# First block's gathers by halves, routing in two halves, and eight modulation tiles moved into the ramp

**Profiler page.** One profiled execution on the slowest core, in us unless ns is written; L12 is line 12 of the kernel. 1 busy time (PEld: TensorE's weight loads), 2 busy tenths in 40 slices (PEclk: granted clock), 3 DMA queues, 4 the chain that ended last, 5 costly groups with the idle time before them and its releaser, 6 DMA issues. The chain is left out here.

```text
span 2804.8 us, 24469 instructions
## 1 busy us (share of the span) xinstructions
PE 1790.1 (64%) x8425; PEld 925.6 (33%) x8425; DVE 1651.2 (59%) x4021; ACT 314.2 (11%) x840; POOL 1464.9 (52%) x1543
## 2 busy tenths in 40 slices
PE   6972385877486657446767665687847667505566
PEld 3562252543153422222325253354314333100011
DVE  3437984546885760783455886445788465585411
ACT  1310002210121000101110100221012100000000
POOL 0004555445655556555554654444666556666764
PEclk8776697789657878768788777778965879857888
DMA  6637799789989999999999998887999999999997
GB/s 253 231 136 303 290 412 375 258 330 396 408 306 384 362 375 398 374 414 412 394 415 362 368 354 319 322 322 288 412 408 332 363 359 411 372 361 375 376 371 286
DMA packets 248330, 980.65 MB, mean 350 GB/s; under 512 B 28000, under 2 KB 29680, under 8 KB 232848
## 3 DMA queue, kind: packets, MB, share of 16 engines
q0 software_dynamic: 221184, 805.40, 74.7%
q1 hardware_dynamic: 25296, 172.75, 15.8%
q10 hardware_dynamic: 1728, 0.95, 0.1%
HBM read 976.47 MB, written 2.52 MB: 349 GB/s over the span
## 5 line engine op out<-in xcount | busy, mean ns | idle before, releaser
L570 POOL DMA_INDIRECT expert<-in_experts,eidx x768 | 731.9, 953 | 862.5 <-DVE dots L1373 233.3
L1373 DVE CUSTOM_DVE_ANT_0 expert<-expert,hb 128x1024 f32<-128x1024 f32 x768 | 898.8, 1217 | 175.0 <-DMA expert<-in_experts,eidx 139.7
L570 POOL DMA_INDIRECT expert<-in_experts,eidx_t x768 | 729.6, 950 | 456.1 <-issue 196.8
L843 PE MATMUL acc<-expert,strip 128*32 128x512 f32 x3072 | 691.7, 712 | 227.8 <-DMA expert<-in_experts,eidx_t 159.1
L843 PEld LDWEIGHTS acc<-expert,strip 128*32 128x32 f32 x3072 | 133.2, 122 | 698.6 <-DMA expert<-in_experts,eidx_t 377.6
L788 PE MATMUL mmb<-hT,wt 128*128 128x128 f32 x1536 | 207.9, 297 | 48.7 <-issue 27.6
L788 PEld LDWEIGHTS mmb<-hT,wt 128*128 128x128 f32 x1536 | 197.5, 211 | 75.7 <-issue 58.0
L646 PE MATMUL mmb<-wt,hT 128*128 128x244 f32 x768 | 190.6, 410 | 35.0 <-DMA wt<-in_w_win 18.5
L626 PE MATMUL mmb<-mods,sel 128*128 128x512 f32 x224 | 142.8, 768 | 95.2 <-ACT rows L860 48.4
L646 PEld LDWEIGHTS mmb<-wt,hT 128*128 128x128 f32 x768 | 162.0, 214 | 67.6 <-issue 46.6
L1304 DVE MAX8 area<-area 128x8 f32<-128x128 f32 x96 | 23.4, 285 | 216.8 <-ACT area L860 212.1
(11 more groups left out here) (178 smaller groups left out, 1624.8 us busy)
## 6 DMA issues: line engine op xcount, KB each, us to landing
wt<-in_w_wq SPq DMA_DIRECT2D x48, 1152.0 KB
wt<-in_w_mod SPq DMA_DIRECT2D x48, 1024.0 KB
wt<-in_w_win SPq DMA_DIRECT2D x32, 976.0 KB
wt<-in_w_wout SPq DMA_DIRECT2D x24, 1024.0 KB
expert<-in_experts,eidx POOLq DMA_INDIRECT x768
expert<-in_experts,eidx_t POOLq DMA_INDIRECT x768
wt<-in_w_uq SPq DMA_DIRECT2D x6, 384.0 KB
x<-in_x_sample SPq DMA_DIRECT2D x2, 512.0 KB, 10.8
```

Of the source, the lines that this page charges most:

```text
L570: pool.indirect_dma_start(expert[:, g % RING, :], None, table, bass.IndirectOffsetOnAxis(at, 0)).then_inc(landed[g % RING], 16)
L843: m = pe.matmul(acc[32 * i:32 * i + 32, cs], strip[:, i, at:at + 32], expert[:, (g + i) % RING, cs], start=k < 4, stop=False, skip_group_c ...
L1373: v.tensor_tensor_reduce(expert[:, r, :], expert[:, r, :], hb[:], 1.0, 0.0, ALU.mult, ALU.add, dots[:, k:k + 1]).then_inc(dot_ready, 1)
```

**Starting point.**

- time, median of 3: 2781.34 us
- profiled execution: 2806.58 us, span 2804.8 us
- PE / DVE / ACT / POOL busy: 64% / 59% / 11% / 52%
- moved by DMA: 980.65 MB, mean 350 GB/s
- gathers' share of DMA time (queue q0): 74.7%
- weight tiles' queue (q1): 15.8%
- granted TensorE clock, mean: 0.77

**Computes.**

```python
mod = silu(cond) @ w_mod + b_mod                       # 6 rows of 1024 per layer and group
h = layer_norm(x) * (1 + sc1) + sh1
mix = attention(h @ w_in) @ w_out                      # differential, latent and grouped-query heads
x = layer_norm(alpha * x + g1 * mix, ln1_g, ln1_b)
h = layer_norm(x) * (1 + sc2) + sh2
s = einsum('bshcd,hckd->bshck', (h @ wq), keys)        # 8 retrieval heads, 2 halves, 128 keys each
s_top, i_top = top_k(s, 16)
best_s, best_i = top_k(s_top[..., 0, :, None] + s_top[..., 1, None, :], 16)   # 16 of 256
experts, gates = i_top pairs of best_i, softmax(best_s)                       # 128 per token
act = gelu(einsum('td,tkd->tk', h, u_tab[experts]))
ff = einsum('tk,tkd->td', gates * act, v_tab[experts])
x = layer_norm(alpha * x + g2 * ff, ln2_g, ln2_b)
```

**Change tried.** Routing (`route`, `topk`, `pick`) is cut in two halves of four heads each, in every block: the first half's scores are finished before the second half's queries begin, and the transposed indices come in two halves, `idx_t` 0 and 1, each released by its own selection. The first block's gathers go in the order 64 u, 64 v, 64 u, 64 v; their sides are, in turn, the sample's projections, the second selection with the sample's norms and keys, and the attention and routing of block S1 (over the last two quarters). The four modulation tiles (0, 5), which stood in the first block, and the four (1, 1), which stood in the second, go into the ramp, which has 20 tiles behind the first eight in place of 12. Of these, four stand between the projections, twelve in the keys and heads as before, two behind a norm step and two behind another. The first block's `h_b` (h transposed back for the dots) goes behind the second route step.

```diff
-    for n in range(WQ_T + 1):
-        out += [("route", l, s, b, n)]
-        if n >= 2:
-            out += [("topk", l, s, b, n - 2)]
-        if n - 2 == R_HEADS // 2 - 1:
-            out += [("pick", l, s, b, i) for i in (0, 1)]
-    return out + [("topk", l, s, b, R_HEADS - 1)] + [("pick", l, s, b, i) for i in (2, 3)] + [("idx_t", l, s, b, 0)]
+    def turn(half, n):
+        return [("route", l, s, b, (WQ_H + 1) * half + n)] + [("topk", l, s, b, WQ_H * half + n - 2)] * (n >= 2)
+
+    def chosen(half):
+        return [("topk", l, s, b, WQ_H * half + WQ_H - 1)] + [("pick", l, s, b, 2 * half + i) for i in (0, 1)]
+
+    for n in range(WQ_H + 1):
+        out += turn(0, n)
+    out += chosen(0) + turn(1, 0) + turn(1, 1) + [("idx_t", l, s, b, 0)]
+    for n in range(2, WQ_H + 1):
+        out += turn(1, n)
+    return out + chosen(1) + [("idx_t", l, s, b, 1)]
...
+HALVES = "u" * HALF + "v" * HALF + "u" * HALF + "v" * HALF
...
-def weave(l, b, side):
+def weave(l, b, *sides, order=BLEND):
...
     gathers_to(4)
-    for x in side:
-        out.append(x)
-        done += cost_of(x)
-        gathers_to(4 + int((2 * SLOTS - 4) * done / cost))
+    at = 4
+    for side, end in sides:
+        cost, done = sum(cost_of(x) for x in side), 0
+        for x in side:
+            out.append(x)
+            done += cost_of(x)
+            gathers_to(at + int((end - at) * done / cost))
+        at = end
     gathers_to(2 * SLOTS)
...
 def early_mod(x):
-    return x[0] == "mod" and x[1] == 0 and x[3] < 5
+    return x[0] == "mod" and (x[1] == 0 or x[3] == 1)
...
-    steps += fill(prompt[:cut], mod_steps(0, (2, 3, 4)), {"k_t": 1, "q_t": 1, "heads": 0.45})
-
-    steps += weave(0, 0, prompt[cut:] + mod_steps(0, (5,)) + win_steps(0, "S") + key_steps(0, "S") + block_steps(0, "S", 1))
-    steps += weave(0, 1, fins(0, 0) + block_steps(0, "S", 2) + mod_steps(1, (0, 1)))
+    first_idx, rest = [[x for x in prompt[cut:] if (x == ("idx_t", 0, "P", 0, 0)) == idx] for idx in (True, False)]
+    mods = mod_steps(0, (2, 3, 4, 5)) + mod_steps(1, (1,))
+    steps += fill(ramp, mods[:4], {"win": 0.6})
+    ramp = fill(prompt[:cut], mods[4:16], {"k_t": 1, "q_t": 1, "heads": 0.45})
+    for x, more in ((("ln_x", 0, "P", 0, 1), mods[16:18]), (("ln_h", 0, "P", 0, 0), mods[18:])):
+        at = ramp.index(x) + 1
+        ramp[at:at] = more
+    steps += ramp
+    sample, norms = [[x for x in win_steps(0, "S") if (x[0] == "prep") == norm] for norm in (False, True)]
+    steps += weave(0, 0, (sample[:3] + first_idx + sample[3:], HALF), (rest + norms + key_steps(0, "S"), 2 * HALF),
+                   (block_steps(0, "S", 1), 2 * SLOTS), order=HALVES)
+    steps += weave(0, 1, (fins(0, 0) + block_steps(0, "S", 2) + mod_steps(1, (0,)), 2 * SLOTS))
...
-        if i > 0:
+        if i == 0:
+            at = steps.index(("route", 0, "P", 0, 1))
+        else:
...
-                    if kind == "v" and k == 0:
-                        pool.wait_ge(t_free, at_idx[l, b] + 1)
+                    if kind == "v" and k % HALF == 0:
+                        pool.wait_ge(t_free, at_idx[l, b, k // HALF] + 1)
...
-                    pe.wait_ge(idx_ready, 2 * (3 * l + b + 1))
-                    bank = t_bank(t)
-                    for half in range(2):
-                        m = pe.transpose(bank[:, half * P:(half + 1) * P], e1_twice[:, half * P:(half + 1) * P], ident[:])
-                    m.then_inc(t_full, 1)
+                    pe.wait_ge(idx_ready, 2 * (3 * l + b) + e + 1)
+                    pe.transpose(t_bank(t)[:, 0:P], e1_twice[:, e * P:(e + 1) * P], ident[:]).then_inc(t_full, 1)
```

More of the change, by code:

```diff
@@ L45 @@
 OUT_T = 4
-WQ_T = 8
+WQ_H = 4
 MOD_T = 4
@@ L155 @@
 LEAD = HALF + 8
-BLEND = "u" * LEAD + ("vvvv" + "uuuu") * ((SLOTS - LEAD) // 4) + "v" * (SLOTS - (SLOTS - LEAD))
+BLEND = "u" * LEAD + ("vvvv" + "uuuu") * ((SLOTS - LEAD) // 4) + "v" * LEAD
+HALVES = "u" * HALF + "v" * HALF + "u" * HALF + "v" * HALF
 H_BACK = 96
-def weave(l, b, side):
+def weave(l, b, *sides, order=BLEND):
     out = []
-    cost, done = sum(cost_of(x) for x in side), 0
     count = {"u": 0, "v": 0}
@@ L168, in gathers_to @@
             at = sum(count.values())
-            kind = BLEND[at]
+            kind = order[at]
             k = count[kind]
-            run = len(BLEND[at:n]) - len(BLEND[at:n].lstrip(kind))
+            run = len(order[at:n]) - len(order[at:n].lstrip(kind))
             if kind == "v":
@@ L203, in plan @@
     steps = [("cond", 0, "", 0, 0)] + first[:2] + p[:1] + first[2:] + mod_steps(0, (0,)) + p[1:]
-    steps += win[:1] + s1[:1] + win[1:2] + s1[1:2] + win[2:5] + s1[2:] + s2[:1] + win[5:6] + s2[1:2] + win[6:9] + s2[2:] + win[9:]
+    ramp = (win[:1] + s1[:1] + win[1:2] + s1[1:2] + win[2:5] + s1[2:] + s2[:1] + win[5:6] + s2[1:2] + win[6:9] + s2[2:]
+            + win[9:])
     prompt = key_steps(0, "P") + block_steps(0, "P", 0)
     cut = prompt.index(("pick", 0, "P", 0, 1)) + 1
-    steps += fill(prompt[:cut], mod_steps(0, (2, 3, 4)), {"k_t": 1, "q_t": 1, "heads": 0.45})
@@ L209, in plan @@
-    steps += weave(0, 0, prompt[cut:] + mod_steps(0, (5,)) + win_steps(0, "S") + key_steps(0, "S") + block_steps(0, "S", 1))
-    steps += weave(0, 1, fins(0, 0) + block_steps(0, "S", 2) + mod_steps(1, (0, 1)))
-    steps += weave(0, 2, fins(0, 1) + fill(ln1_steps(1, "P", 0) + win_steps(1, "P"), mod_steps(1, (2, 3)), {"win": 1})
-                   + fill(key_steps(1, "P") + block_steps(1, "P", 0), mod_steps(1, (4, 5)),
-                          {"k_t": 1, "q_t": 1, "mix": 1, "wout": 1, "ln_x": 1}))
@@ new lines, in plan @@
+    steps += weave(0, 1, (fins(0, 0) + block_steps(0, "S", 2) + mod_steps(1, (0,)), 2 * SLOTS))
+    steps += weave(0, 2, (fins(0, 1) + fill(ln1_steps(1, "P", 0) + win_steps(1, "P"), mod_steps(1, (2, 3)), {"win": 1})
+                   + fill(key_steps(1, "P") + block_steps(1, "P", 0), mod_steps(1, (4, 5)),
+                          {"k_t": 1, "q_t": 1, "mix": 1, "wout": 1, "ln_x": 1}), 2 * SLOTS))
+    steps += weave(1, 0, (fins(0, 2) + ln1_steps(1, "S", 1) + ln1_steps(1, "S", 2) + win_steps(1, "S") + key_steps(1, "S")
+                   + block_steps(1, "S", 1), 2 * SLOTS))
@@ L218, in plan @@
+    steps += weave(1, 1, (fins(1, 0) + block_steps(1, "S", 2), 2 * SLOTS))
+    steps += weave(1, 2, (fins(1, 1), 2 * SLOTS)) + fins(1, 2)
     return with_h(steps)
@@ L272, with route_of @@
 EARLY = sum(early_mod(x) for x in MODS)
-def route_banks(e, mm):
-    return (mm + 1, mm) if e == 1 else (mm, mm + (e < WQ_T))
+def route_of(e, mm):
+    half, n = divmod(e, WQ_H + 1)
+    head = WQ_H * half + n
+    queries, scores = head if n < WQ_H else None, head - 1 if n > 0 else None
+    return queries, scores, mm + (n == 1), mm + (1 < n < WQ_H)
 def banks_used(x):
@@ L288, in banks_used @@
     if kind == "route":
-        return (e < WQ_T) + (e > 0), 0
+        return 2 - route_of(e, 0)[:2].count(None), 0
     return {"idx_t": (0, 1), "gelu": (0, 1), "cond": (0, 1), "mod": (1, 0), "row": (2, 0), "h_t": (0, 2), "win": (1, 0), "k_t": (0, 2), "q_t": (1, 2), "qm_t": (0, 1),
@@ L327, in load_plan @@
             tiles.append([("wout", l, e), i, i])
[L328 to L331, removed]
+        if kind == "route":
+            queries, scores = route_of(e, 0)[:2]
+            if scores is not None:
+                next(x for x in reversed(tiles) if x[0] == ("wq", l, scores))[2] = i
+            if queries is not None:
+                tiles.append([("wq", l, queries), i, i])
     out = []
@@ L550, in _ @@
                 if kind == "idx_t":
-                    at_idx[l, b] = t
+                    at_idx[l, b, e] = t
                 if kind not in "uv":
@@ L780, in _ @@
                         at_wq = {}
-                    at_q, at_s = route_banks(e, mm)
+                    to_ask, to_score, at_q, at_s = route_of(e, mm)
                     def queries():
@@ L790, in queries @@
                         m.then_inc(mm_full, 1)
-                        at_wq[e] = at_q, w
+                        at_wq[to_ask] = at_q, w
                     def scored():
-                        use, w = at_wq[e - 1]
+                        use, w = at_wq[to_score]
                         bank = mm_bank(at_s)
@@ L797, in scored @@
                         for i in range(2):
-                            m = pe.matmul(bank[:, i * P:(i + 1) * P], qT[:, (e - 1) % 2, i, :],
+                            m = pe.matmul(bank[:, i * P:(i + 1) * P], qT[:, to_score % 2, i, :],
                                           w[:, 2048 + i * P:2048 + (i + 1) * P], start=True, stop=True)
                         m.then_inc(mm_full, 1)
-                    if e == 1:
+                    if e % (WQ_H + 1) == 1:
                         scored()
-                    if e < WQ_T:
+                    if to_ask is not None:
                         queries()
-                    if e > 1:
+                    if e % (WQ_H + 1) > 1:
                         scored()
                 if kind == "idx_t":
```

(34 more changed lines are left out.)

**Outcome.** Slower: a run takes 0.79% more time than it did.

The kernel after takes 2801.4 us (median of 10 runs, 2792.35 to 2806.21) against 2780.42 us for the kernel before in the same series (10 runs, 2765.53 to 2785.84): ratio 1.0079, 95% interval 1.0058 to 1.0099, so 22 us (2780.42 x 0.0079) slower. The profiled execution of after took 2804.5 us. That of before took 2806.58 us and lies above all timed runs of before, so the two spans (2802.7 and 2804.8 us) don't show the difference. What follows compares stretches and waits in the traces, and lengths of the whole kernel by the ratios.

A forecast was written before the change was run, and what follows sets the result against it. The prediction took transfers to bound the kernel once the first gather is out; 46 us from the first block plus 10 from tiles, less 4 for the ramp and 7 for routing, gave 45 us less: 2736 us, 2706 to 2770.

The forecast's parts named there:

- Once the first gather is out, the transfers bound this kernel: From the first gather on, DMA transfers set the time, 415 GB/s in a good stretch; gathers are three quarters of DMA time.
- The estimate of 46 us: First block's gathers: 151 MB at 370 GB/s take 408 us in place of 454, 46 less.
- Its starting figure: First block before the change: 234 gathers out at 650 us, 256th at about 684; some 155 MB in 454 us.
- The first quarter: First u half: VectorE would serve dots alone; from 260 to 320 us 13 gathers per 30 us went where 23 fit.
- the sum: Whole kernel: 46 + 10 - 4 - 7 = 45 us gained, with nothing behind giving it back.
- The rival that was named: Five blocks' extra index waits stall v products, about 10 us each, and the third quarter wins nothing: about 2795 us; slower 0.07.
- a third quarter bound by VectorE: First block's third quarter, dots beside attention, is VectorE-bound and wins nothing; part of the case for about 2795 us.
- the 7 us that the forecast had for it: Routing cut in two in all six blocks: one more drain and two index-transpose waits per block on TensorE, costing 7 us.
- 10 us for the four that leave the second block: Four modulation tiles leave a transfer-bound stretch behind the first block: 4.2 MB, about 10 us gained.
- 4 us in the ramp: Ramp: four of eight tiles join the projections, where TensorE has no gap, at 1.07 us each, costing 4 us.

**Why the prediction was wrong.**

The forecast was 2736 us (2706 to 2770), 45 us less; measured were 2801.4 us, 21 us more than 2780.42. Main cause: the first block's gathers by halves, with their sides, cost some 22 us where they were to win 46. With the order and sides of before put back into the kernel after, and nothing else, the ratio to the kernel before was 0.9998 (0.9971 to 1.0025) in place of 1.0079 (1.0058 to 1.0099). The step that failed is the first one, that transfers bound this block: halving its bytes hardly shortened it, so there was no gain to be had. Why the new order is slower, and not just no faster, is less sure: the runs point to the places where the order changes from u to v.

**"Once the first gather is out, the transfers bound this kernel" failed for the first block.** The low rates there (313 and 206 GB/s) were read as lost time that a fuller DMA queue would give back. With rows of 2 KB in place of 4 KB in this block, 67 MB less, the kernel before needed 457.9 us from the first to the 256th gather instead of 463.8, and the whole kernel's ratio was 0.9977 (0.9942 to 1.0013). At half the bytes and nearly the same length, the transfers can't be what sets it. What does was not measured by a run; what is left is the rest of the block, the sample's projections, norms, attention and routing, which TensorE, VectorE and ScalarE take in one fixed order between the dots and products (TensorE was busy 292 us and VectorE 295 us of the 457.9, so neither is full, which leaves the order and its waits). The estimate of 46 us divided bytes by a rate, 151 MB by 370 GB/s, and that was the term to fail. Its starting figure was off too: 234 gathers were counted out at 650 us and the 256th was put at 684 us; the trace has 227, and the 256th at 695.0 us.

**The first quarter went as told, and it did not matter.** 42 gathers went out from 260 to 320 us instead of 26, and the 65th gather came at 321 us, 24 us sooner than before. But those gathers ran ahead of the work, not the work itself. The sample's projections ended at 358 us in place of 427, and yet the multiplication that makes the sample's latent queries, the start of its attention, began at 471.58 us against 466.17 us before. TensorE's timelines, before and after:

```profile
466.17 2.77 PE L685 MATMUL mmb<-wt,area 128*128 128x384 f32 x4
...
471.58 1.46 PE L712 MATMUL mmb<-wt,area 128*128 128x384 f32 x4
```

It stands behind the products of 64 v tiles in TensorE's order, where it stood behind 24, and these stand behind the border from u to v.

**The borders were not in the sum.** A v tile can't be used before all 64 dots of its half are made and their gelu is through ScalarE and TensorE. Before, 8 more u gathers stood behind the first half, and then v and u in turn, so that dots went on freeing buffers. By halves only v tiles follow: 15 fill the ring and GpSimd stops. In the kernel after it waited 24.59 us at the first border, 5.45 and 6.46 us behind it, and 15.36 us at the last. At the first the dots were done in time; the tanh waited 21 us in ScalarE's order behind the copies of the eight projections that the change had packed into this quarter. These projections were themselves held up, by slow stretches of TensorE whose cause is not known (last section).

The kernels with their waits, in the order of their times (the waits and the last column from one trace each):

| kernel | ratio | wait at the first border, us | at the last border, us | first gather to latent queries, us |
|---|---|---|---|---|
| order of before put back into the kernel after | 0.9998 | 7.24, at the 83rd gather | 12.22, at the 208th | 231.4 |
| three projections moved behind the first border | 1.0039 | 15.33 | 16.50 | 238.0 |
| the kernel after | 1.0079 | 24.59 | 15.36 | 238.9 |
| u and v mixed from the 97th to the 160th gather | 1.0106 | 24.06 | 14.30 | 244.3 |
| second selection put into the first quarter as well | 1.0189 | 42.55 | 15.90 | 267.8 |

The time rises with the first wait (the third and fourth kernels, 24.59 and 24.06 us, can't be told apart), and with the start of the attention. That the borders are the cause is argued from this, not shown. All neighbours in the table but the last two overlap in their intervals. The edits that changed the first wait, 15.33 and 42.55 us, moved side work as well. The last border stood in all four kernels that are slower, and none removed it alone, so how the loss divides between the two is open. And the traces don't show where the 22 us are: in the kernel after the latent queries come only 7 us later than with the old order put back, in traces of kernels with the old order that start spans 224.7 to 235.8 us, the two blocks are as long (475.7 and 473.9 us), and GpSimd's waits over the whole block add up to the same (232 and 231 us). Only for the last kernel does the trace show what the ratio says: 29 us later than in the kernel after, and 31 us slower.

**The rival that was named was the wrong one.** It put the loss on stalls at the extra index transposes, 10 us in each of five blocks, and on a third quarter bound by VectorE. Its 2795 us lies near the 2801.4 measured, by luck: the cut routing alone measured 1.0022 (0.9992 to 1.0051), 6 us in all six blocks, which is about the 7 us that the forecast had for it, and mixing u and v across the second and third quarter won nothing. A later theory, that the second selection came too late (406 us in place of 312), fell too: put back to its early place, in the first quarter, the kernel became 31 us slower than the kernel after.

**The tiles went as forecast.** Alone they measured 0.9958 (0.9929 to 0.9987), 12 us, where the forecast had 10 us for the four that leave the second block, less 4 us in the ramp. The first gather came at 232.70 us in the kernel after (233.68 before), so the ramp took eight tiles without getting visibly longer; first gathers lie between 219.0 and 236.4 us in the nine traces, so 1 us says little. In the first block the four tiles that left it were worth nothing that can be seen: its window was 464.6 us with them gone and 463.8 without the change. The gain appears in the second block, where four tiles are gone.

**What to carry to other kernels.**

A low DMA rate in a stretch is not proof that the stretch gets shorter when the rate rises: halve the bytes of that stretch alone and see whether its length moves, before dividing bytes by a rate. Where a ring of buffers is shared by tiles that different engines free, look at each point where the kind of tile changes: if the new kind can't be freed until a chain through in-order engines is done, the ring fills and the queue stops, for as long as the side work that stands ahead of that chain. The old order, which keeps tiles that can be freed in the mix across such a point, had shorter waits there (7.24 us in place of 24.59); moving three projections out of the way of the chain cut the first from 24.59 to 15.33 us. And where the traces of two kernels don't show a difference that their timed runs do, say so before naming a wait as the cause.

**What the runs showed that was not expected.**

In the first u half of the kernel after, TensorE takes the sample's projections, with no wait that the profile shows, at a crawl. Its timeline:

```profile
240.25 10.05 PE L673 MATMUL mmb<-wt,hT 128*128 128x244 f32 x48
...
262.91 0.56 PE L673 MATMUL mmb<-wt,hT 128*128 128x244 f32 x1 [2.24 <-issue]
265.71 0.56 PE L673 MATMUL mmb<-wt,hT 128*128 128x244 f32 x1 [2.24 <-issue]
268.51 0.56 PE L673 MATMUL mmb<-wt,hT 128*128 128x244 f32 x1 [2.24 <-issue]
...
343.72 13.95 PE L673 MATMUL mmb<-wt,hT 128*128 128x244 f32 x57 [0.84 <-issue]
```

48 of these go through in 10.05 us, then they come one in 2.80 us, later one in 1.4 or 2.1 us, and from 343.72 us on 57 in 13.95 us. Two windows, at the start of the crawl and just behind its end (stretch, length, then busy us and instructions of PE, PEld, DVE, ACT and POOL, granted clock, DMA share, GB/s):

```profile
250.00:255.00 5.00, 1.40 (x5) 0.56 (x3) 4.80 (x7) 0.00 (x0) 3.74 (x4) 1.00 1.03 413
344.00:347.00 3.00, 3.00 (x9) 2.42 (x9) 0.00 (x0) 0.56 (x1) 0.00 (x0) 0.50 1.03 408
```

The crawl starts while the granted clock is still at its higher level, 2.4 GHz (1.00), with 5 matmuls in 5 us. The clock then falls to the lower level, 1.2 GHz (0.50 in the windows from 260 to 320 us), and it is still there from 344 to 347 us, where nine come in 3.00 us, without a gap. So the lower clock follows the crawl and doesn't explain it. The Trainium skill, page "TensorE: Matmul & The Clock Gate", section on the HAM clock gate, says that an idle array is gated to 1.2 GHz and a busy one runs at 2.4; the trace agrees, in that the clock fell behind a stretch in which TensorE had 1.40 us of work in 5.

The crawl ends about 2.6 us behind the last gather before the ring was full (340.16 us + 0.94), and DMA is at a share of 1.03 up to that time and a little beyond. It came back in the traces of the other kernels with the order by halves (in the variant with three projections moved, 31.5 us of such gaps between 253 and 295 us), and for some 10 us at a time, twice, with the old order put back. It is part of what made the projections end at 357.70 us, and so the tanh late; how much of the loss it makes is not known. In the kernel before the same projections ran beside gathers at 402 to 415 GB/s with 62 of them in 15.72 us, so full DMA alone is not the cause; what is was not tried.
